# Output projection of twelve row tiles by seven block products a pair, with the sums of activations on GpSimd

**Profile.** The page is one execution under the profiler, slowest core; times in us unless marked ns, Lnnn a source line. Parts: engine busy times, 40 slices in busy tenths (PEclk is TensorE's granted clock), DMA queues, the critical chain, the costliest instruction groups (busy, mean ns, idle before and its releaser), DMA issues.

```text
span 684.9 us, 11666 instructions; the slowest of 8 cores (683.1 to 684.9 us)
## 1 busy us (share of the span) xinstructions
PE 663.4 (97%) x3617; PEld 333.2 (49%) x3678; DVE 381.9 (56%) x846; ACT 290.0 (42%) x614; POOL 174.7 (26%) x263
## 2 busy tenths in 40 slices
PE   5899999999999999999999999999999999999995
PEld 2655444475455454554444444444444444444442
DVE  3674687532654636333457676684555555555556
ACT  4672343242322223222577777733433233323445
POOL 2000265130313213010365576640101010101000
PEclk9999999999999999999999999999999999999998
DMA  8891258960095831319092040055343445344503
GB/s 199 225 276 30 34 76 126 149 96 4 3 152 79 136 63 14 64 24 146 3 144 40 7 73 1 1 123 139 77 125 98 124 109 131 93 115 117 138 16 124
DMA packets 57102, 63.29 MB, mean 92 GB/s; under 512 B 33617, under 2 KB 39889, under 8 KB 57042
## 3 DMA queue, kind: packets, MB, share of 16 engines
q0 software_dynamic: 17632, 27.56, 27.3%
q1 hardware_dynamic: 39120, 34.39, 18.3%
q10 hardware_dynamic: 290, 0.59, 0.3%
HBM read 74.10 MB, written 8.39 MB: 120 GB/s over the span
## 4 chain that ended last, share of the span: by engine, by line
PE 92%; DMA 3%; DVE 2%; issue 1%; ACT 1%; DVEq 0%; SPq 0%; ACTq 0%
PE ps L388 35%; PE ps L517 16%; PE ps L418 10%; PE ps L540 8%; PE ps L489 8%; PE ps L561 7%; DMA sb_mixT<-x 3%; PE ps L454 2%; PE ps L503 1%; PE ps L476 1%; PE ps L468 1%; PE ps L369 1%; PE ps L405 1%; DVE sb_regB L998 1%; DVE sb_regA L1028 0%
## 5 line engine op out<-in xcount | busy, mean ns | idle before, releaser
L388 PE MATMUL ps<-sb_regA,sb_regB 128*128 128x512 bf16 x1126 | 259.3, 378 | 2.1 <-ACT sb_regB L759 0.3
L388 PEld LDWEIGHTS ps<-sb_regA,sb_regB 128*128 128x128 bf16 x1160 | 110.2, 97 | 123.8 <-issue 0.2
L517 PE MATMUL ps<-sb_wout,sb_mixT 128*128 128x512 bf16 x500 | 112.5, 379 | 0.6
L759 ACT ACTIVATE sb_regB<-ps 128x512 bf16<-128x512 f32 (+1 forms) x85 | 48.5, 572 | 106.3 <-PE ps L418 49.4
L517 PEld LDWEIGHTS ps<-sb_wout,sb_mixT 128*128 128x128 bf16 x512 | 50.0, 98 | 59.9
L759 ACT ACTIVATE sb_mixT<-ps 128x512 bf16<-128x512 f32 x64 | 38.2, 597 | 85.4 <-PE ps L388 85.4
L1376 POOL TENSOR_TENSOR sb_mixT<-sb_mixT,sb_regB 128x512 bf16<-128x512 bf16 x32 | 37.0, 1156 | 140.7 <-DVE sb_regB L1081 136.1
L418 PE MATMUL ps<-sb_regA,sb_regB 128*128 128x410 bf16 x400 | 70.2, 336 | 0.0
L1074 DVE SCALAR_TENSOR_TENSOR sb_regB<-sb_regB,sb_convw 128x512 bf16<-128x512 bf16 x56 | 59.1, 1056 | 6.2 <-DVE sb_regB L1070 0.5
L540 PE MATMUL ps<-sb_regB,sb_regA 128*128 128x512 bf16 x252 | 57.7, 379 | 0.2
L561 PE MATMUL ps<-sb_regB 128*128 128x512 bf16 x243 | 55.9, 379 | 1.2 <-DVE sb_regA L1168 0.9
(11 more groups left out here) (136 smaller groups left out, 710.7 us busy)
## 6 DMA issues: line engine op xcount, KB each, us to landing
sb_regB<-w_in POOLq DMA_DIRECT2D x48, 256.0 KB, 7.0
sb_mixT<-x SPq DMA_DIRECT2D x16, 512.0 KB, 7.2
sb_regA<-x SPq DMA_DIRECT2D x16, 512.0 KB, 4.1
out<-sb_regA SPq DMA_DIRECT2D x14, 512.0 KB, 2.6
sb_wout<-w_kv POOLq DMA_DIRECT2D x4, 1024.0 KB, 13.3
sb_wout<-w_out POOLq DMA_DIRECT2D x4, 1024.0 KB, 11.9
sb_wout<-w_qt POOLq DMA_DIRECT2D x1, 2048.0 KB, 19.5
sb_wout<-w_xo POOLq DMA_DIRECT2D x1, 2048.0 KB, 19.8
```

Of the source, the lines that this page charges most:

```text
L388: ins = e.matmul(out=ps[:, :], lhsT=wblk[:, slot, k, :], rhs=hT[:, k, 2 + tg * 512:2 + (tg + 1) * 512], start=(k == 0), stop=(k == 7))
L517: ins = e.matmul(out=psf[S1B[cg]][:, :], lhsT=mixT[:, jc, t * 128:(t + 1) * 128], rhs=wout[:, jc, cg * 512:(cg + 1) * 512], start=(n == 0) ...
L759: e.activation(out=out, in_=psf[n % 3][:, 0:width], func=func).then_inc(s_of[g[0]], 1)
```

**Starting point.**

- time, median of three runs: 686.84 us (lowest 686.15)
- the profiled execution's span: 684.9 us (cores 683.1 to 684.9)
- TensorE busy: 663.4 us, 97%
- VectorE busy: 381.9 us, 56%
- ScalarE busy: 290.0 us, 42%
- GpSimd busy: 174.7 us, 26%
- product with `w_out` (L517), TensorE: 500 matmuls in the trace (512 in the program), 112.5 us

**Computes.**

```
def mixer_sublayer(h, ...):
    ...
    a  = a * silu(za)                              # (B, S, 1024)
    bo = bo * silu(zb)                             # (B, S, 1024)
    return concatenate([a, bo], axis=-1) @ w_out   # (B, S, 2048) @ (2048, 1024)

def memory_cross_attention(h, m, w_q, w_kv, w_xo): # 4 heads, 256 keys
    ...
    return softmax(q k / 16) v @ w_xo

def reference(x, ...):                             # x (4, 4096, 1024) float32
    x = x + mixer_sublayer(rms_norm(x), ...)
    x = x + memory_cross_attention(rms_norm(x), rms_norm(mem), ...)
    return rms_norm(x)
```

**Change tried.**

```
+        def pe_product(e, bank, lhs, rhs, first):
+            for k in range(8):
+                ins = e.matmul(out=psf[bank][:, :], lhsT=lhs[:, k, :], rhs=rhs(k), start=(first and k == 0),
+                               stop=(k == 7), skip_group_check=True)
+            ins.then_inc(s_pr, 1)
...
+        def pe_p6(e, q):
+            a, b = pair(q)
+            if q == 0:
+                e.wait_ge(s_t, 4)
+            e.wait_ge(s_e1, q + 1)
+            e.wait_ge(s_lf, 4 * q + 3)
+            pe_product(e, BBANK, sums(q)[1], lambda k: T2[:, k, :], False)
+
+        def pe_p2(e, q):
+            a, b = pair(q)
+            e.wait_ge(s_e1, q + 1)
+            pe_product(e, ABANK, left(a, 1), lambda k: B21[:, k, :], False)
+
+        def pe_p3(e, q):
+            e.wait_ge(s_e5, q + 1)
+            e.wait_ge(s_lf, 4 * q + 4)
+            pe_product(e, CBANK, sums(q)[2], lambda k: B22[:, k, :], False)
...
         def pe_attention(e):
...
-            for n in range(2, NT - 1):
-                pe_s1(e, n, 0)
-                pe_s1(e, n, 1)
-                pe_scores(e, n - 1, 0)
-                pe_scores(e, n - 1, 1)
-                if n < NT - 2:
-                    pe_out(e, n - 2, 0)
-                    pe_out(e, n - 2, 1)
...
+            for q in range(NPAIR):
+                a, b = pair(q)
+                pe_p1(e, q)
+                pe_p5(e, q)
+                pe_p6(e, q)
+                pe_scores(e, a - 1, 0)
+                pe_scores(e, a - 1, 1)
+                pe_p2(e, q)
+                pe_p3(e, q)
+                pe_p7(e, q)
+                pe_out(e, a - 2, 0)
+                pe_out(e, a - 2, 1)
+                pe_p4(e, q)
+                if q < NPAIR - 1:
+                    pe_out(e, a - 1, 0)
+                    pe_out(e, a - 1, 1)
+                pe_scores(e, a, 0)
+                pe_scores(e, a, 1)
...
+        def act_e1(e, q):
+            a, b = pair(q)
+            e.wait_ge(s_pr, 7 * q + 1)
+            e.wait_ge(s_xa1, 2 * a)
+            e.activation(out=psf[BBANK][:, :], in_=psf[ABANK][:, :], func=AF.Copy).then_inc(s_e1, 1)
...
+            for q in range(NPAIR):                     # ScalarE
+                a, b = pair(q)
+                act_e1(e, q)
+                act_e5(e, q)
+                act_u2(e, q)
+                if q == 0:
+                    act_sqb(e, 0)
+                act_exp(e, a - 1)
+                act_sqa(e, a)
+                act_sqb(e, a - 2)
+                act_sqa(e, b)
+                if q < NPAIR - 1:
+                    act_sqb(e, a - 1)
+                act_exp(e, a)
...
+            e.tensor_tensor(out=out[:, r, :], in0=in0[:, r, :], in1=in1[:, r, :], op=ALU.subtract).then_inc(s_t, 1)
...
+            for q in range(NPAIR):                     # VectorE
+                a, b = pair(q)
+                if q >= 1:
+                    dve_fin(e, a - 3)
+                dve_share(e, a - 2)
+                dve_max(e, a - 1, 0)
+                dve_max(e, a - 1, 1)
+                dve_block(e, q, 4, ABANK, a, 0, 0)
+                dve_share(e, a - 1)
+                dve_block(e, q, 5, CBANK, a, 1, 2)
+                dve_cast(e, a)
+                dve_block(e, q, 6, BBANK, b, 1, 1)
+                if q == 0:
+                    dve_fin(e, 0)
+                dve_add2(e, a - 2, 0)
+                dve_add2(e, a - 2, 1)
+                dve_block(e, q, 7, BBANK, b, 0, 0)
+                dve_cast(e, b)
+                if q < NPAIR - 1:
+                    dve_add2(e, a - 1, 0)
+                dve_fin(e, a - 2)
+                if q < NPAIR - 1:
+                    dve_add2(e, a - 1, 1)
+                dve_max(e, a, 0)
+                dve_max(e, a, 1)
...
+        def pool_s13(e, q):
...
+            e.tensor_tensor(out=S1, in0=left(b, 0), in1=left(b, 1), op=ALU.add).then_inc(s_lf, 1)
+            e.wait_ge(s_lf, 4 * q + 1)
+            e.tensor_tensor(out=left(b, 0), in0=left(a, 0), in1=left(b, 0), op=ALU.subtract).then_inc(s_lf, 1)
...
+        def pool_pre(e, q):
...
+            e.tensor_tensor(out=x1(b)[:, 512:1024], in0=x1(b)[:, 512:1024], in1=E5, op=ALU.add).then_inc(s_px, 1)
...
+            e.tensor_tensor(out=x1(a)[:, 512:1024], in0=x1(a)[:, 512:1024], in1=U2, op=ALU.add).then_inc(s_px, 1)
...
+            for q in range(NPAIR):                     # GpSimd
+                a, b = pair(q)
+                pool_pre(e, q)
+                if q == 0:
+                    pool_rsb(e, 0)
+                if q < NPAIR - 1:
+                    pool_s13(e, q + 1)
+                    pool_s2(e, q + 1)
+                pool_rsa(e, a)
+                if q < NPAIR - 1:
+                    pool_s4(e, q + 1)
+                pool_rsb(e, a - 2)
+                pool_rsa(e, b)
+                if q < NPAIR - 1:
+                    pool_rsb(e, a - 1)
```

More of the change, by code:

```diff
@@ L20 @@
 STAGE = list(range(5, 16)) + [1, 2]
-NX1 = 4
+NX1 = 6
+NREG = 3
+NPAIR = 6
 NS2 = 3
-REGB = 35200
+REGB = 36224
 W_EL = 8192
@@ L164, in build_program @@
         wout = sb("wout", [128, 16, 1024], BF16)
-        kT = sb("kT", [128, 8, 256], BF16)
-        vT = sb("vT", [128, 8, 256], BF16)
+        kvT = sb("kvT", [128, 16, 256], BF16)
         ident = sb("ident", [128, 128], BF16)
@@ L174, in build_program @@
         mhalf = sb("mhalf", [128, 4], F32)
+        epsb = sb("epsb", [128, 1], F32)
         regB = sb("regB", [128, REGB], BF16)
@@ L178, in build_program @@
         psT = {b: psf[b][:, :].bitcast(BF16) for b in range(4, 8)}
+        kT, vT = kvT[:, 0:8, :], kvT[:, 8:16, :]
         hT = regA[:, 0:16400].rearrange("p (k n) -> p k n", k=8)
@@ L225, in build_program @@
         WcT = ar.alloc([8, 128], BF16)
-        gub = vT[:, :, :].rearrange("p c m -> p (c m)").rearrange("p (a b) -> p a b", a=4)
-        gv = [gv0, kT[:, :, :].rearrange("p c m -> p (c m)").rearrange("p (a b) -> p a b", a=4)]
+        gub = vT.rearrange("p c m -> p (c m)").rearrange("p (a b) -> p a b", a=4)
+        gv = [gv0, kT.rearrange("p c m -> p (c m)").rearrange("p (a b) -> p a b", a=4)]
         grow = Rb.rearrange("p h s -> p (h s)")
@@ L238, in build_program @@
         km = ar.alloc([8, 1024], BF16)
+        U2 = ar.alloc([512], F32)
         assert ar.off <= late_end, (ar.off, late_end)
+        x1f = regB[:, W_EL:W_EL + 2048].bitcast(F32)
+        assert W_EL + 2048 <= x1_off
         ar = Arena(regA, 16400)
-        x1 = ar.alloc([NX1, 1024], F32)
+        x1a = ar.alloc([4, 1024], F32)
         gfin = ar.alloc([1024], F32)
@@ L245, in build_program @@
         sq2 = ar.alloc([1024], BF16)
-        ar = Arena(regB, late_end + NSLOT * 1024)
+        S1h = ar.alloc([8, 128], BF16)
+        ar = Arena(regB, REGB)
         ar.off = late_end
@@ L263, in build_program @@
         d13, r13, troot = ar.alloc([1], F32), ar.alloc([1], F32), ar.alloc([1], F32)
+        T2, T4 = ar.alloc([8, 512], BF16), ar.alloc([8, 512], BF16)
+        x1e = ar.alloc([1024], F32)
+        E5 = ar.alloc([512], F32)
+        T1 = kvT[:, :, :].rearrange("p c m -> p (c m)").rearrange("p (k n) -> p k n", k=8)
+        B11, B12 = wout[:, 0:8, 0:512], wout[:, 0:8, 512:1024]
+        B21, B22 = wout[:, 8:16, 0:512], wout[:, 8:16, 512:1024]
         xg14 = x1T[:, :, :, :].rearrange("p a k t -> p (a k t)").bitcast(F32)
@@ L272, in xst, with x1, pair, s1no @@
             return mixT[:, STAGE[i % NXS if i < 16 else i - 14], :].bitcast(F32)
+        def x1(t):
+            s = t % NX1
+            return x1a[:, s, :] if s < 4 else (x1e, x1f)[s - 4]
+        def pair(q):
+            return NREG + 2 * q, NREG + 2 * q + 1
+        def s1no(t):
+            return t if t < NREG else NREG
+        def left(t, kh):
+            return mixT[:, 8 * kh:8 * kh + 8, t * 128:(t + 1) * 128]
+        def sums(q):
+            t = pair(q)[0] - 2 if q else 2
+            return S1h, left(t, 0), left(t, 1)
+        def t3(k):
+            return mixT[:, 2 * k:2 * k + 2, 0:256]
         def yrow(j):
@@ L293, in build_program @@
         s_wsb, s_tril, s_gfin = sem("wsb"), sem("tril"), sem("gfin")
-        s_x = {i: sem("x%d" % i) for i in NORM}
+        s_x = [sem("x%d" % n) for n in range(8)] + [sem("mem%d" % n) for n in range(2)]
         s_wb = [sem("wb%d" % n) for n in range(NSLOT)]
@@ L299, in build_program @@
         s_wv = [sem("wv%d" % n) for n in range(2)]
+        s_t, s_t3, s_lf, s_pr = sem("t"), sem("t3"), sem("lf"), sem("pr")
+        s_e1, s_e5, s_u2, s_px = sem("e1"), sem("e5"), sem("u2"), sem("px")
         s_x1 = [sem("x1_%d" % n) for n in range(NX1)]
-        s_st = [sem("st%d" % n) for n in range(NX1)]
+        s_st = [sem("store%d" % n) for n in range(NX1)]
         s_xh, s_gmix8 = sem("xh"), sem("gmix8")
@@ L333, in build_program, with x_landed @@
         s_q15, s_t15, s_d15, s_r15, s_g15, s_f15 = sem("q15"), sem("t15"), sem("d15"), sem("r15"), sem("g15"), sem("f15")
+        def x_landed(e, i):
+            if i < 16:
+                e.wait_ge(s_x[i % 8], 16 * (i // 8 + 1))
+            else:
```

(243 more changed lines are left out.)

41 lines of the change are left out of this document (20 added, 21 removed).

**Forecast.** The prediction took TensorE alone to bound the kernel from the last projection to the tail. Its terms, -10.35 + 1.2 + 1 + 0.9, gave about -7.3 us, so 679.5 us, between 676.4 and 686.0.

**After the run.** The kernel now needs 1.1% less time.

| | before | after |
|---|---|---|
| time, median | 686.5 us | 678.6 us |
| ratio after to before, 95% interval | | 0.9885 [0.9873, 0.9897] |
| span of the profiled execution | 684.9 us | 676.6 us |
| TensorE busy | 663.4 us | 656.9 us |
| VectorE busy | 381.9 us | 414.6 us |

The kernel is 7.9 us faster, 1.15% with an interval of 1.0 to 1.3%. That is real, and within 2%.

The account below looks back on a forecast made before the run.

Parts of the forecast that it names:

- The gain of 10.35 us: From last projection to tail: eight of a pair's 128 matmuls removed, 1.73 us a pair, 10.35 us over six, at most.
- The copy of P1 by ScalarE as a close fit: In each pair, product 6 adds onto ScalarE's copy of product 1; it just fits, 0 to 0.3 us a pair allowed.
- GpSimd's sums holding VectorE: In each pair, GpSimd's long runs hold VectorE's two-source and cast passes; 2 to 4 us of slack, 0.2 us allowed.
- The weight sums at the start: Six VectorE and eight GpSimd passes at the start fall into 31 us of TensorE work; 1 us allowed.
- The way to a slower kernel: Two 2.3 us holds a pair reach TensorE ahead of transposes: 27.6 us against 10.35, time 704 us; chance of slower 0.05.

**Why the prediction was right, and where its terms were not.**

The main cause of the 7.9 us (686.5 to 678.6) is 48 matmuls that TensorE no longer runs where it alone bounds the kernel, less 2.7 us that two waits cost in the start-up and the first pair. With one product of each pair computed twice, so that a pair has eight again, the kernel took 688.24 us, and a pair 27.63 us in place of 25.91, all of it TensorE. With the sums of the later pairs left out and one weight sum made later, both waits were gone and the time was 675.9 us, 10.6 us below the kernel before: the whole 10.35 us of the matmuls and 0.3 us of a shorter wait at the end.

- **The gain of 10.35 us, six times eight matmuls of 0.2156 us.** This held. From the second pair on the chain of waits is TensorE in every piece and a pair takes 25.91 us, as forecast; the 1.72 us that one more product costs there is the price that was used.
- **The copy of P1 by ScalarE as a close fit, with 0.9 us allowed in all.** It fits, and costs nothing: in the second pair it ends 0.38 us before the product that adds onto it begins. The allowance was for a wait that did not come.
- **GpSimd's sums holding VectorE, 1.2 us allowed over six pairs, with slack of 2 to 4 us ahead of the transposes.** The mechanism was right, the place and the size of the slack were not. What is near is not a transpose but the add that empties the bank of U3 before P4: it stands behind a division and a cast in VectorE's queue, and is done 0.34 us before P4 needs it. In the second pair the division is held for 1.57 us, which just fits; in the first pair GpSimd begins the next pair's sums later, 9.3 us after P1 in place of 7.5, the division is held for 3.63 us, and TensorE waits for 1.28 us. By the timeline GpSimd is late there because of the last weight sums (to 491.25 us) and of two small operations for tile 0's norm, which it does in this pair alone ahead of the sums (493.79 to 494.67); no run moved either. With the sums of the later pairs left out and nothing moved, that wait was gone and the time 677.2 us. So it is luck that the 1.2 us allowed stands against 1.3 measured: one pair paid all, four paid nothing, and the sixth has no sums to make.
- **The weight sums at the start, 1 us.** They cost 1.1 us of idle time, by one step: the two passes for T4 (3.31 us) stand in VectorE's queue ahead of tile 0's division, whose transpose tile 0's output product waits for. With the later pairs' sums left out, and T4 then made after that tile's adds, the wait was gone, and the time fell by another 1.3 us.
- **The sum.** Forecast were -7.3 us and 679.5, measured -7.9 and 678.6. Of the 0.9 us between the two times, 0.3 is the time before, 686.8 in the forecast and 686.5 in the result. The rest is the copy's 0.9 us, allowed for and not paid, and the 0.3 us of the last wait, less the 0.5 us by which the two waits cost more (2.7) than the two terms allowed (2.2).
- **The way to a slower kernel, two holds of 2.3 us a pair that reach TensorE.** From the second pair on no hold reached TensorE, but little was missing: with one more sum of 2.12 us on GpSimd in four pairs, TensorE waited for 1.52 us in each, and the kernel took 685.1 us. The step at fault is that GpSimd's load was held against the pair's length (11.7 of 25.9 us; the sums took 11.0) and not against the stretch in which VectorE has work that is wanted next.

**What to carry to other kernels.**

Where one engine is busy without a gap, work taken from it is worth its own length, and the question is only what the added work does to the passes that this engine waits for next. Measure slack at each wait of that engine, not as the idle share of the others: here GpSimd had 10 us free in each pair, and 2.1 us more of it cost 1.5. When a loop runs without waits and the time still misses the sum, look at its first turn, where the helpers are at other work and come late.

**What the runs showed of the hardware.**

The timeline of the second pair of the changed kernel, VectorE and GpSimd from 520 to 525 us (start, length, engine):

```profile
520.22 2.12 POOL L1646 TENSOR_TENSOR sb_regA<-sb_mixT 128x1024 bf16<-128x1024 bf16 x1
520.81 1.56 DVE L1306 TENSOR_SCALAR sb_regB<-sb_regB 128x2 f32<-128x2 f32 x1 [0.18 <-DVE sb_regB L1300]
...
522.48 2.12 POOL L1648 TENSOR_TENSOR sb_mixT<-sb_mixT 128x1024 bf16<-128x1024 bf16 x1
...
523.06 1.56 DVE L1306 TENSOR_SCALAR sb_regB<-sb_regB 128x2 f32<-128x2 f32 x1
...
524.54 0.68 DVE L1394 TENSOR_TENSOR sb_regB<-ps,sb_regB 128x512 f32<-128x512 f32 x1
524.56 2.12 POOL L1657 TENSOR_TENSOR sb_mixT<-sb_regA,sb_mixT 128x1024 bf16<-128x1024 bf16 x1
...
525.14 0.15 DVE L1313 RECIPROCAL sb_regB<-sb_regB 128x2 f32<-128x2 f32 x1
```

VectorE's scalings and divisions, which go from SBUF to SBUF, waited while GpSimd ran a sum from SBUF to SBUF, and each of the 17 that began beside a sum of 128x1024 was let in when that sum was done, even where the next sum followed at once. The scaling of two elements that begins at 520.81 us, while S1 runs, took 1.56 us and ended with S1; the one at 523.06 ended at 524.62, with S3 (524.60), though S2 had begun at 524.56. The two passes of the division in the first pair, one by one (timeline of VectorE, 497.5 to 499 and 499.2 to 501.1 us), show what makes up their 3.63 us:

```profile
497.56 1.55 DVE L1316 TENSOR_SCALAR sb_regB<-sb_regB 128x256 bf16<-128x256 bf16 x1
...
499.03 2.16 DVE L1316 TENSOR_SCALAR sb_regB<-sb_regB 128x256 bf16<-128x256 bf16 x1
```

The first ended just behind S3 (499.03); the second began when S2 already ran (from 498.99) and ended just behind it (501.11). So a row of short passes beside a run of sums can cost one sum for each pass, and the same two passes cost 0.48, 1.57 or 3.63 us by where in GpSimd's run they came. One sum is not always the whole of it: in the kernel before, the pass that took 4.38 us began while GpSimd issued a transfer (444.50 to 445.35 us) and was held over the three sums behind it, to 448.75 us; no run here shows what made that difference. VectorE held GpSimd as well: in the start-up S3, begun at 466.66 us beside a weight sum of VectorE that ended at 467.61, took 2.93 us in place of 2.12.

Two kinds of pass were not held: VectorE's adds that read PSUM, 0.68 us at 524.54, beside S2, and its reciprocals, 0.15 us at 525.14, also beside S2. The Trainium skill, in "SBUF — State Buffer" under "SBUF: two separate sides", says that a VectorE instruction in a two-port mode, or with two SBUF inputs, and a GpSimd instruction share a pair of SBUF ports under an exclusive lock, which the one that starts first holds for its whole instruction, so that the other one is blocked fully. The scalings above agree, with 1.56 us for a pass of 0.23. Under "Who interferes with whom" the same page says that a VectorE instruction with at most one SBUF input, outside the two-port modes, does not contend; the 0.68 us of those adds agrees.
